# Mixer weights and scores in other PSUM banks, ahead of the third head's convolution

**Profiler page.** The page is one execution under the profiler, slowest core; times in us unless marked ns, Lnnn a source line. Parts: engine busy times, 40 slices in busy tenths (PEclk is TensorE's granted clock), DMA queues, the critical chain, the costliest instruction groups (busy, mean ns, idle before and its releaser), DMA issues.

```text
span 1065.7 us, 13588 instructions; the slowest of 8 cores (1054.7 to 1065.7 us)
## 1 busy us (share of the span) xinstructions
PE 1030.5 (97%) x4813; PEld 850.9 (80%) x4813; DVE 794.1 (75%) x1067; ACT 547.6 (51%) x849; POOL 189.4 (18%) x164
## 2 busy tenths in 40 slices
PE   7999999999999999999999999999899999999987
PEld 5788888888888888887888888898677889778775
DVE  6857666766766766675878797877977837999887
ACT  7533333333333333344434476655365746688676
POOL 2602202221220220220000000036244323000000
PEclk9999999999999999999999999999999999999999
DMA  7024333423424333499887675694154399999992
GB/s 218 22 81 118 105 84 109 129 79 106 122 74 115 119 107 82 153 243 274 259 264 217 191 216 160 187 250 146 47 163 153 120 251 306 310 312 316 316 326 97
DMA packets 128036, 185.10 MB, mean 174 GB/s; under 512 B 8827, under 2 KB 65201, under 8 KB 127970
## 3 DMA queue, kind: packets, MB, share of 16 engines
q1 hardware_dynamic: 119522, 153.98, 49.0%
q0 software_dynamic: 8448, 30.27, 8.8%
HBM read 159.31 MB, written 24.90 MB: 173 GB/s over the span
## 4 chain that ended last, share of the span: by engine, by line
PE 80%; DVE 10%; DMA 5%; ACT 3%; issue 1%; SPq 0%; DVEq 0%; ACTq 0%
PE acc L472 25%; PE acc L474 25%; PE acc L473 25%; DVE w_lo L458 3%; DMA w_raw<-ffn_w 3%; DVE keys L1616 2%; DMA down_raw<-ffn_w 2%; ACT w_hi L454 1%; PE acc L791 1%; PE acc L1778 1%; PE acc L1772 1%; PE acc L2314 1%; DMA w_raw<-w_in 1%; PE acc L1372 1%; PE acc L1876 0%
## 5 line engine op out<-in xcount | busy, mean ns | idle before, releaser
L458 DVE TENSOR_TENSOR w_lo<-w_raw,w_hi 128x1024 fp32r<-128x1024 f32 x135 | 172.3, 1299 | 42.7 <-ACT w_hi L454 41.0
L454 ACT ACTIVATE w_hi<-w_raw 128x1024 fp32r<-128x1024 f32 x150 | 156.4, 1057 | 68.2 <-PE acc L474 43.8
L472 PE MATMUL acc<-S_hi,item_hi 128*128 128x512 f32 x336 | 130.7, 389 | 0.0
L473 PE MATMUL acc<-S_lo,item_hi 128*128 128x512 f32 x336 | 130.7, 389 | 0.0
L474 PE MATMUL acc<-S_hi,item_lo 128*128 128x512 f32 x336 | 130.7, 389 | 0.0
L472 PE MATMUL acc<-item_hi 128*128 128x512 f32 x308 | 121.0, 393 | 2.4 <-DVE item_lo L910 2.4
L473 PE MATMUL acc<-item_lo,item_hi 128*128 128x512 f32 x308 | 120.6, 391 | 0.0
L474 PE MATMUL acc<-item_hi,item_lo 128*128 128x512 f32 x308 | 120.4, 391 | 0.0
L910 DVE TENSOR_TENSOR item_lo<-item_f,item_hi 128x512 fp32r<-128x512 f32 x85 | 73.0, 859 | 60.9 <-ACT item_hi L895 60.9
L472 PE MATMUL acc<-A_hi,item_hi 128*128 128x512 f32 x284 | 112.9, 398 | 0.7 <-DVE A_lo L709 0.7
L474 PE MATMUL acc<-A_hi,item_lo 128*128 128x512 f32 x284 | 111.9, 394 | 0.0
(11 more groups left out here) (366 smaller groups left out, 2114.5 us busy)
## 6 DMA issues: line engine op xcount, KB each, us to landing
w_raw<-ffn_w SPq DMA_DIRECT2D x66, 512.0 KB, 14.5
w_raw<-w_in SPq DMA_DIRECT2D x46, 512.0 KB, 5.9
quarter<-ffn_w SPq DMA_DIRECT2D x88, 256.0 KB, 4.1
down_raw<-ffn_w SPq DMA_DIRECT2D x88, 256.0 KB, 5.6
down_raw<-hid_dram SPq DMA_DIRECT2D x77, 256.0 KB, 4.7
hid_dram<-hid_sum POOLq DMA_DIRECT2D x11, 1024.0 KB, 6.0
hid_dram<-hid_f POOLq DMA_DIRECT2D x11, 512.0 KB, 3.2
x_in<-x SPq DMA_DIRECT2D x8, 512.0 KB, 10.2
```

Of the source, the lines that this page charges most:

```text
L454: nc.scalar.activation(w_hi[:, b % SPLIT, :], w_raw[raw_slot(b)][:, :], ACT.Copy).then_inc(whi_ready, 1)
L458: nc.vector.tensor_tensor(w_lo[:, b % SPLIT, :], w_raw[raw_slot(b)][:, :], w_hi[:, b % SPLIT, :].bitcast(F32), ALU.subtract).then_inc(wlo_ ...
L472: nc.tensor.matmul(acc, a_hi, b_hi, start=first, stop=False, skip_group_check=more)
L473: nc.tensor.matmul(acc, a_hi, b_lo, start=False, stop=False, skip_group_check=more)
```

**Starting point.**

| | before |
|---|---|
| median of 3 runs | 1062.76 us |
| lowest run | 1061.19 us |
| the profiled execution's own time | 1067.59 us |
| its span, slowest core (cores 1054.7 to 1065.7) | 1065.7 us |
| TensorE busy | 1030.5 us, 97% |
| VectorE busy | 794.1 us, 75% |
| ScalarE busy | 547.6 us, 51% |
| the chain that ended last | TensorE 80%, VectorE 10%, DMA 5%, ScalarE 3% |

**Reference program.**

```python
def reference(x, p, ...):
    h = h + MACARON * rms_norm(swiglu(rms_norm(h, ffn1_norm_pre[i]), ffn1_w1[i], ffn1_w2[i]), ffn1_norm_post[i])
    mix = token_mixer(rms_norm(h, mix_norm_pre[i]), w_in[i], b_gates[i], conv_w[i], conv_b[i], ...)
    h = h + rms_norm(mix, mix_norm_post[i])
...
    mqk = jax.nn.silu(centred_depthwise_conv(jnp.concatenate([mq, mk], axis=-1), conv_w, conv_b))
...
        d_log = jnp.where(tril, b[..., :, None] - b[..., None, :] + li[..., None, :], -jnp.inf)
        inter = b + m_prev[..., None]
        m_row = jnp.maximum(inter, jnp.max(d_log, axis=-1))
        w_intra = jnp.exp(d_log - m_row[..., None])
        sc = jnp.einsum('nhjd,nhtd->nhjt', qc, kc) * w_intra
```

**Modification.** The transpose of the convolution's rows, and the copy of its result to SBUF, go from the start of the first feed-forward part to behind step 50 of the down-projection. In the mixer, the exponents, scores and their weights use the first bank of `ps[1]` and the second of `ps[2]` in turn, instead of the two banks of `ps[3]`; only the inverse stays there. TensorE therefore waits for the first head's convolution and not for the third's before the weights. The orders of ScalarE, VectorE and TensorE around it are changed: `splits(B_SIG + 3)` and the gates' parts stand ahead of the third and fourth convolution, the third head's SiLU behind the exponentials, and four `sig_pe` stand ahead of the weights instead of five, the next four between them.

```diff
--- before.py
+++ after.py
@@ -822,8 +822,6 @@
                                  "P5": out_done(u - 2, OUT_C12), "P6": out_done(u - 2, OUT_X)}[product])
                 elif u == 1:
                     pe.wait_ge(ulo0, len(TURNS))
-                    if product == "P6":
-                        pe.wait_ge(vecs_ready, 1)
             elif product == "P2":
                 pe.wait_ge(*kept(u, 1))
             elif product == "P3":
@@ -843,10 +841,6 @@
             for n, upto in enumerate((12, 16, 18, 22, 26, 30, 32)):
                 first_pe(pe, n)
                 start_turns(pe, (8, 12, 16, 18, 22, 26, 30)[n], upto)
-            pe.wait_ge(vecs_in, 32)
-            pe.wait_ge(ulo0, len(TURNS))
-            nc.tensor.transpose(VEC_ACC, vec_rows[:, :], ident[0:KD * (TAPS + 1), 0:KD * (TAPS + 1)]
-                                ).then_inc(rows_turned, 1)
             first_pe(pe, 7)
 
             def down_step(step):
@@ -858,6 +852,8 @@
                         pe.wait_ge(*out_done(UNITS - 2 + n, OUT_C21))
                     else:
                         pe.wait_ge(y_added, Y_PARTS[n - 2])
+                    if step == VECS_BEHIND // GROUPS * GROUPS + GROUPS:
+                        pe.wait_ge(vecs_ready, 1)
                 right, left = ((UNIT_ITEMS + 2 * step + i) % SLOTS for i in range(2))
                 for i in range(4):
                     tok = slice(i * P, (i + 1) * P)
@@ -873,6 +869,11 @@
                 down_step(step)
                 if step in TURN_BEHIND:
                     mix_turn(pe, TURN_BEHIND.index(step))
+                elif step == VECS_BEHIND:
+                    pe.wait_ge(vecs_in, 32)
+                    pe.wait_ge(y_added, Y_PARTS[step // GROUPS - 1])
+                    nc.tensor.transpose(VEC_ACC, vec_rows[:, :], ident[0:KD * (TAPS + 1), 0:KD * (TAPS + 1)]
+                                        ).then_inc(rows_turned, 1)
 
         def item_hi_act(act, m):
             if m >= SLOTS:
@@ -1155,8 +1156,6 @@
             sums(1, SUMS[1:3])
             first_half_dve(dve, 0)
             lo(PRODUCTS + 4)
-            dve.wait_ge(rows_turned, 2)
-            nc.vector.tensor_copy(vecs[:, :], VEC_ACC).then_inc(vecs_ready, 1)
             sums(1, SUMS[3:])
             first_half_dve(dve, 1)
             lo(PRODUCTS + 5)
@@ -1217,6 +1216,9 @@
                     continue
                 if step >= 2 * GROUPS + 2 and step % GROUPS == 2:
                     down_out(step // GROUPS - 1)
+                if step == VECS_BEHIND + 2:
+                    dve.wait_ge(rows_turned, 2)
+                    nc.vector.tensor_copy(vecs[:, :], VEC_ACC).then_inc(vecs_ready, 1)
                 for what, i in MIX_DVE.get(step, ()):
                     {"post": post_norm, "add": mix_add, "pre": pre_norm, "rest": mix_rest, "split": split_lo}[what](dve, i)
             return lambda: down_out(PRODUCTS - 1)
@@ -1255,6 +1257,8 @@
         TURN_BEHIND = (67, 68, 71, 72)
         STAGE_BEFORE = (36, 38, 40, 42, 70, 72, 74)
         STREAM_BEFORE = 66
+
+        VECS_BEHIND = 50
         MIX_ACT = {58: (("first", 0),), 59: (("first", 1),), 61: (("second", 0),), 62: (("second", 1),), 63: (("first", 2),),
                    64: (("first", 3),), 67: (("second", 2),), 68: (("second", 3),), 71: (("keep", 0),), 72: (("keep", 1),),
                    74: (("split", 0),), 75: (("keep", 2),), 76: (("keep", 3), ("split", 1))}
@@ -1727,6 +1731,10 @@
 
 
         def bank(n):
+
+            return ps[2][:, HALF:2 * HALF] if n % 2 else ps[1][:, 0:HALF]
+
+        def inverse_bank(n):
             return ps[3][:, (n % 2) * HALF:(n % 2 + 1) * HALF]
 
         def flat(x):
@@ -1737,7 +1745,8 @@
             pe.wait_ge(row_act, 10)
             pe.wait_ge(identr_ready, 1)
 
-            pe.wait_ge(conv_step, KEY_STEPS * 3)
+            pe.wait_ge(conv_step, KEY_STEPS)
+            pe.wait_ge(attk_ready, 1)
             for v in range(VB):
                 if v >= 2:
                     pe.wait_ge(exp_done, v - 1)
@@ -1818,12 +1827,12 @@
             pe.wait_ge(den_dve, 5)
             if v >= 2:
                 pe.wait_ge(p_made, v - 1)
-            nc.tensor.matmul(bank(v + 1), sel_r[:, v, :], flat(spread_r[:, :, :]), start=True, stop=True
+            nc.tensor.matmul(inverse_bank(v + 1), sel_r[:, v, :], flat(spread_r[:, :, :]), start=True, stop=True
                              ).then_inc(r_done, 1)
 
         def inverse_dve(dve, v):
             dve.wait_ge(r_done, v + 1)
-            nc.vector.tensor_tensor(weighed[:, v, :], weighed[:, v, :], bank(v + 1), ALU.mult).then_inc(p_made, 1)
+            nc.vector.tensor_tensor(weighed[:, v, :], weighed[:, v, :], inverse_bank(v + 1), ALU.mult).then_inc(p_made, 1)
             if v == 1:
                 dve.wait_ge(p_made, 2)
                 nc.vector.tensor_tensor(weighed[:, 1, :], weighed[:, 1, :], weighed[:, 0, :], ALU.add
@@ -2713,12 +2722,10 @@
             splits(B_SIG + 1)
             key_silu(act, 1)
             keys_left(act, 2)
-            splits(B_SIG + 2)
+            splits(B_SIG + 3)
+            keys_left(act, 3)
             gates_parts_act(act)
-            splits(B_SIG + 4)
-            keys_left(act, 3)
             splits(B_SIG + 5)
-            key_silu(act, 2)
             own_max_exp(act)
 
             def between(v):
@@ -2727,6 +2734,7 @@
                 elif v == 4:
                     sig_keep(act, 0)
             weights_act(act, between)
+            key_silu(act, 2)
             key_silu(act, 3)
             splits(B_SIG + 11)
             sig_keep(act, 1)
@@ -2833,11 +2841,10 @@
             dve.wait_ge(tables_in, 16 * 4)
             gates_dve_c(dve)
             assert row_steps[0] == ROW_STEPS
-            splits(B_SIG + 2)
-            convolve_keys(dve, 2, lambda n: splits(B_SIG + 1 + n) if n in (2, 3) else None)
+            splits(B_SIG + 3)
             gates_parts_dve(dve)
-            convolve_keys(dve, 3)
-            splits(B_SIG + 6)
+            convolve_keys(dve, 2, lambda n: splits(B_SIG + 4) if n == 0 else None)
+            convolve_keys(dve, 3, lambda n: splits(B_SIG + 6) if n == 0 else None)
             scores_dve(dve, splits)
             dve.wait_ge(window_in, 16)
             den_dve_(dve)
@@ -2899,11 +2906,11 @@
         def _(pe):
             ffn1_pe(pe)
             project_pe(pe)
-            for m in range(5):
+            for m in range(4):
                 sig_pe(pe, m)
 
             def between(v):
-                for m in {6: (5,), 8: (6, 7)}.get(v, ()):
+                for m in {2: (4,), 4: (5,), 6: (6,), 8: (7,)}.get(v, ()):
                     sig_pe(pe, m)
             weights_pe(pe, between)
             scores_pe(pe)
```

**Estimate beforehand.** TensorE, busy for 97% of the span, was taken to bound the kernel, leaving only its idle and lower-clock time to win. Early wait 3 plus mixer 1.5 made 4.5 us, so 1062.8 becomes 1058 us, range 1053 to 1062.

**After the run.** The edit hardly moved the run time (-0.38%).

| | before | after |
|---|---|---|
| median of 11 runs each | 1062.87 us | 1059.67 us |
| lowest run | 1060.83 us | 1057.79 us |
| ratio, 95% interval | | 0.9962 [0.9950, 0.9974] |
| span of the profiled execution, slowest core | 1065.7 us | 1056.0 us |
| mean span of its 8 cores | 1059.9 us | 1051.9 us |

The change makes the kernel 0.38% faster, 4.0 us of 1062.9 by the ratio, and 2.8 to 5.3 us by its interval. The medians hold slow executions too (one of 11 before and three of 11 after, at 1142 to 1193 us), the ratio only the fast ones, which is why the medians lie 3.2 us apart and not 4.0. The two profiled executions differ by more (8.0 us on the mean of the cores). They can be compared stage by stage, with the first start of a line on each core as a mark; the table holds the means over the 8 cores.

What follows compares the result with a forecast made beforehand.

Steps and rivals of the forecast that it cites:

- The early wait costs 2.2 us and half of the clock's loss: Early first feed-forward part: removing TensorE's wait at the vectors' transpose gains 2.2 us plus half of 1.8 us, 3 us.
- The transpose and its copy cost nothing in the down-projection: Down-projection: the moved transpose and copy find TensorE with two steps of work in hand and cost nothing.
- The mixer gives 1.5 us of the 7 us in view: Mixer: of 7 us seen in TensorE's w_lo wait and low clock, 1.5 us are won.
- 4 us were forecast: Mixer: the weights start when gm_lo and spread_lo are made, about 4 us earlier than 774.4.
- the pause would move and not vanish: Mixer: VectorE, nearly full with the same work, delays the fourth head's keys, so TensorE waits at the scores instead.
- The path of this term: Mixer: VectorE's last convolution ends about 785, one SiLU (1.06 us) follows, exponentials and a table load stand ahead.
- The forecast's time for the fourth head's keys: Mixer: the scores need these keys, ready only at 788.6 us before; the scores now start near 787.
- The strongest way to the other side: Mixer: pause moves before the scores, lowers their clock, convolution ends 3 us later, early gain lost: 1065 us; no separate chance.

Runs made afterwards that it cites:

- the run with the mixer's part alone: The kernel after the change, with the transpose and copy of the convolution vectors put back to their old place: 1110.24 us, ratio 1.0006, on the second chip.
- the run with the turn alone: The kernel before, with only the transpose of the convolution vectors and its copy moved to the down-projection: 1107.63 us, ratio 0.9967, on the second chip.

**Why the prediction held, and where its sum was off.**

The forecast was 1058 us, 4.5 us less; the change brought 4.0 us by the ratio (2.8 to 5.3 by its interval). **The main cause of the measured gain is one wait early in the first feed-forward part.** TensorE's list had a small transpose, with a wait for all 32 turns, ahead of a product that needs only the first 16. With the transpose, its wait and its copy moved, and nothing else changed, the kernel took 1107.63 us against 1110.6 (0.9967, on the chip where this was tried); with all the rest of the change and the wait left there it took 1110.24 (1.0006).

- *The early wait costs 2.2 us and half of the clock's loss, 3 us together.* The place and the mechanism were right, the size was too small. From the eight transposes ahead of the pause to the start of the next product but one, TensorE took 10.6 us on seven of eight cores, and 9.1 us on the one core whose clock stayed at 1.00. After the change it took 6.3 to 6.4 us on all eight. So the pause was worth 2.7 us and not 2.2, as the transpose and the start behind it cost something too, and the lower clock (0.79 from 52 to 60 us) was worth 1.5 us and not 0.9: it went away completely, so all of its loss had to be counted. The forecast had read 1.8 us for the whole loss from a window of 16 us, which also holds time at the lower clock in which TensorE was idle. The mixer's first turn of rows came 4.2 us earlier on the mean of the cores. On the second chip, 4.2 us were won at the place as well, and 3.2 us of them were left at that turn. Swapping the transpose and the product, with nothing moved to the down-projection, showed the same clock of 1.00 and gave 0.9975.
- *The transpose and its copy cost nothing in the down-projection.* Held: the kernel with this move alone has the whole early gain. In the profile after, VectorE waits 1.3 us for TensorE at the copy, at 597 us, and TensorE waits for no other engine there.
- *The mixer gives 1.5 us of the 7 us in view.* Mis-sized: the stretch from the turn of the queries to the first attention score became 0.7 us shorter on the first chip (86.4 to 85.7 us on the mean of the cores) and not shorter on the second (87.2 and 87.3 us). The 7 us were not worked out; counted as at the early wait, the rows give 4.6 + 3.4 = 8.0 us. The weights began 6.7 us earlier behind the turn of the queries (50.9 us, not 57.6), where 4 us were forecast, but from there to the first score it took 4.0 us more (15.5 us, not 11.5), and the scores 2.1 us more (19.4 us, not 17.3). That the pause would move and not vanish was right, and so was the reason, VectorE's unchanged amount of work. The waits after show it in three pieces, 2.3, 2.0 and 1.7 us, and with 2.1 us of taps taken from VectorE the stretch became 2.2 us shorter. TensorE's idle time in the stretch even rose, from 5.6 to 6.1 us on the mean of the cores. What fell is the time lost to a lower clock (length times the missing share of the granted clock), from 2.1 to 0.9 us, so the 0.7 us are clock and not idle time.

The path of this term was wrong as well. The forecast had the end of the last convolution, with one SiLU behind it. VectorE applies each tap of a convolution in two pieces: a long one of 1008 or 1016 columns that reads the accumulator in PSUM, and a narrow one of 8 or 16 columns that reads `edges` in SBUF. Its timeline after has the `gm_lo` part (762.15), a narrow piece that lasts 1.16 us, the `w_lo` of the seventh block of gate weights (774.12), another narrow piece of 1.20 us, and the last piece of the convolution:

```profile
762.15 1.35 DVE L1726 TENSOR_TENSOR gm_r<-row_a,gm_r 64x1152 fp32r<-64x1152 f32 x1 [1.27 <-ACT spread_r L1716]
...
768.21 1.16 DVE L1620 SCALAR_TENSOR_TENSOR keys<-edges,vecs,keys 128x8 f32<-128x8 f32 x1
...
774.12 1.22 DVE L458 TENSOR_TENSOR w_lo<-w_raw,w_hi 128x1024 fp32r<-128x1024 f32 x1
...
776.45 1.20 DVE L1620 SCALAR_TENSOR_TENSOR keys<-edges,vecs,keys 128x8 f32<-128x8 f32 x1
...
780.32 0.23 DVE L1620 SCALAR_TENSOR_TENSOR keys<-edges,vecs,keys 128x16 f32<-128x16 f32 x1
```

GpSimd's in the same stretch:

```profile
766.06 3.28 POOL L463 TENSOR_TENSOR w_lo<-w_raw,w_hi 128x1024 fp32r<-128x1024 f32 x1 [6.87 <-ACT w_hi L454]
774.56 3.05 POOL L463 TENSOR_TENSOR w_lo<-w_raw,w_hi 128x1024 fp32r<-128x1024 f32 x1 [5.22 <-ACT w_hi L454]
```

TensorE's wait for that `w_lo`:

```profile
775.40 0.50 PE L472 MATMUL acc<-w_hi,own_hi 128*128 128x512 f32 x1 [2.05 <-DVE w_lo L458]
```

ScalarE's: two exponentials, the table load, two SiLUs:

```profile
777.55 1.09 ACT L1766 ACTIVATE weighed<-acc 128x512 f32<-128x512 f32 x2 [2.59 <-PE acc L1754]
778.66 1.28 ACT L1596 ACT_TABLE_LOAD   x1
779.95 2.00 ACT L1596 ACTIVATE keys<-keys 128x1024 f32<-128x1024 f32 x2
```

The forecast's time for the fourth head's keys was good. Counted from the turn of the queries (718.8 us before and 713.8 us after, on the two profiled cores), it had them, and with them the scores, at 68.2 us. The keys were ready at 68.2 us (781.95), where it was 69.8 us before; the first scores, which need other keys, had started at 65.4 us and then waited. The way there was another. The convolution ends at 780.55, but ScalarE loads the table at 778.66 and runs the third head's SiLU before the fourth's. So the end of the convolution holds up nothing, if only by some 0.3 us (an estimate: with 1.06 us for a SiLU, the fourth head's starts at 780.9). It was the `w_lo` at 774.12 that set this. TensorE waited 2.0 us for it, the last exponents came behind it, and ScalarE sat idle for 2.6 us until 777.55. So the chain leaves VectorE at this `w_lo`, 5 us before the convolution ends. With GpSimd's two subtractions cut short, the `w_lo` came 0.9 us earlier, the end of the convolutions 1.9 us, and the stretch became 1.1 us shorter where the clock held, which fits the `w_lo`.

Three things ate what was left. First, the new order puts two of GpSimd's subtractions into VectorE's last two convolutions where the order before had one: the narrow pieces cost 0.23 us alone, and 1.16 and 1.20 us here, 1.9 us in excess; before it was 0.6 us in the same two convolutions. Of this only the first piece lies ahead of the `w_lo` that counts, 0.9 us. Second, half of the cores (1, 5, 6, 7) now have a clock of 0.89 between the first exponent and the first score: there it takes 15.9 to 16.0 us, and 15.0 to 15.1 us on the cores with a clock of 1.00. Third, the gain was read from the slowest core, and the cores differ. That core had the 4.6 us wait, and the slowest core after has a stretch 1.9 us shorter than it (86.8 and 84.9 us); on two others (0 and 6) the longest was 3.2 us, and their stretch was 1.5 us shorter to begin with (85.3 and 85.2 us); they gained nothing, and came out at 85.6 and 86.2 us.

- *The strongest way to the other side: the pause moves before the scores, lowers the clock and the early gain is lost, 1065 us.* Its mechanism is in the traces, at a smaller size. A lower clock costs about 0.6 us on four of eight cores after the change (35.2 us against 34.6 from the first exponent to the attention score). With GpSimd's two subtractions cut short, five of eight cores had a clock of 0.92 in the scores, and lost 1.6 us there. Nothing later took the early gain back.

The two errors had opposite signs: 1.2 us too little for the early part, 0.8 us too much for the mixer. That the sum came within 0.5 us of the measured gain is in part luck, and a difference of that size lies inside the measured interval.

**What to carry to other kernels.**

On an engine that works strictly in order, look at each wait for what the instructions right behind it need: a short instruction with a wide wait, put ahead of work that could run, costs the whole wait and can cost a lower clock behind it, as it did here on seven of eight cores. Count the clock's loss whole when the pause that causes it goes. When a pause is bound by another engine's unchanged amount of work, moving waits and buffers around it brings little; find the last instruction on that engine that somebody waits for, and ask what a third engine will run beside it in the new order.

**What the runs showed of the hardware.**

VectorE and GpSimd hold each other up. A piece of the convolution that reads `edges` and `keys` from SBUF takes 0.23 us alone; started while a GpSimd subtraction runs, it ends with it: 768.21 + 1.16 = 769.37 against 766.06 + 3.28 = 769.34, and 776.45 + 1.20 = 777.65 against 774.56 + 3.05 = 777.61. The long pieces, which read the keys' accumulator from PSUM, take 1.27 us beside GpSimd as without it. It goes the other way too: GpSimd's subtraction takes 2.4 us alone and 3.0 to 3.3 us when it starts under a VectorE subtraction of two SBUF tiles, and cut to 16 columns it still took 1.13 us under one and 0.22 alone. The Trainium skill, "SBUF — State Buffer", section "SBUF: two separate sides", states this as an exclusive lock: a VectorE operation with two SBUF inputs and a GpSimd operation that reads SBUF share a pair of ports, and whoever starts first keeps it for the whole instruction. The traces agree, by the ends above.

A pause of 2.2 us in TensorE's list was followed by the lower clock level (1.2 GHz, a matmul every 0.43 us) for some 3.4 us on seven of eight cores before the change, and on all eight in the run with the mixer's part alone; on the eighth core the same pause left it at 1.00. In the mixer after the change, the same first pause of 2.2 us lowered the clock on four cores and not on the four others. On those four the slower matmuls filled most of the next pause (0.4 to 1.1 us, where it was 2.0 us on the others), so that the lower clock lost 1.8 us but made the time from the first exponent to the attention score only 0.6 us longer.

The same kernel takes 1062.9 us on one chip and 1110.6 us on another. On the second, the clock is below 1.00 in stretches without any wait of TensorE: 0.94 from 150 to 450 us of the run with the turn alone, where TensorE is busy throughout and its matmuls of 512 columns start every 0.26 us at times and every 0.23 us at others. The Trainium skill, "TensorE: Matmul & The Clock Gate", Part 1, states that a die is held at 13/16 of the clock, 1.95 GHz, once three of its cores run dense matmuls; 512 columns would take 0.263 us by that, an estimate from the page. The second chip's 0.26 us agrees with that clock, but it was not held: some two thirds of the steps from 150 to 450 us were of 0.22 or 0.23 us under the same load. The first chip does not agree: with the same dense matmuls on all eight cores its clock was 1.00 from 150 to 450 us. There the measurement decides.
